# The banded half's turnings placed between items of the last projection chunk of an encoder kernel

### Which function is being tuned?

```python
def token_mixer(h, w_in, sink, g_oa, g_ob, w_out, cos, sin):
    n, S, _ = h.shape
    cuts = [D_A, D_A + D_KV_A, D_A + 2 * D_KV_A, D_A + 2 * D_KV_A + D_B, D_A + 2 * D_KV_A + 2 * D_B]
    qa, ka, va, qb, kb, vb = jnp.split(h @ w_in, cuts, axis=-1)
...
    oa, _ = banded_attention(qa, ka, va, WINDOW_A, S, sink)
    oa = rms_norm(oa.reshape(n, S, D_A).astype(h.dtype), g_oa)
...
    ob = dilated_mixture(qb, kb, vb)
    ob = rms_norm(ob.reshape(n, S, D_B).astype(h.dtype), g_ob)
    return jnp.concatenate([oa, ob], axis=-1) @ w_out
...
    for l in range(DEPTH):
        x = x + token_mixer(rms_norm(x, g_mix[l]), w_in[l], sink_a[l], g_out_a[l], g_out_b[l], w_out[l], cos, sin)
        x = x + cross_attention(rms_norm(x, g_cross[l]), mem, g_mem[l], w_cq[l], w_ckv[l], w_co[l])
        x = x + conv_ffn(rms_norm(x, g_ffn[l]), w_gu[l], conv_w[l], conv_b[l], w_down[l])
    return rms_norm(x, g_final)
```

### What was edited?

The B1 projection's last chunk (items from 48 on) gets the turnings between its items, two after every five from the fifth on, and the reload behind it. The woven list then covers steps 25 to 36 in place of 25 to 35, and the output projection's list covers steps 37 to 49 in place of 39 to 49.

```diff
--- before.py
+++ after.py
@@ -204,13 +204,23 @@
     return out
 
 
+def turned_beside(last):
+
+    out = []
+    for i, step in enumerate(last):
+        out.append(step)
+        k, part = divmod(i - 4, 5)
+        if 0 <= k < KD // 2 and part in (0, 2):
+            out.append([turn_items("out", k)[part // 2]])
+    return out + [[("unspill", 0)]]
+
+
 def beside_last_stage():
 
-    out = [[item] for k in range(KD // 2) for item in turn_items("out", k)] + [[("unspill", 0)]]
     late = [[("memload", b, TURNED) for b in range(3)]]
     late += [[item] for k in (KD // 2, KD // 2 + 1) for item in turn_items("out", k)]
     late += [[("scale", "mem", b)] for b in range(3)] + [[("square", "ob0", t)] for t in range(NT)]
-    return out, weave_steps(first_half_out(), late)
+    return weave_steps(first_half_out(), late)
 
 
 def mem_keys():
@@ -318,10 +328,9 @@
     a, b = len(units("A")) // 2 + OVER, (len(units("A")) + len(units("B0"))) // 2 + OVER
     items += weave(steps[:a], side[:-3] + spread(side[-3:], third[:SOONER], 3))
     oa = [[("square", "oa", t)] for t in range(NT)] + [[("rstd", "oa", part)] for part in range(4)]
-    items += weave(steps[a:b - 1], spread(oa, third[SOONER:], 3))
-    turned, beside = beside_last_stage()
-    items += weave(steps[b - 1:b + 2], turned)
-    items += weave(steps[b + 2:], beside)
+    side = spread(oa, third[SOONER:2 * 3 * KD], 3) + turned_beside(third[2 * 3 * KD:])
+    items += weave(steps[a:b], side)
+    items += weave(steps[b:], beside_last_stage())
 
     turn = [("t", "mem", b, half) for b in range(NM) for half in range(2)]
     beside = [turn_items("out", 6), turn_items("out", 7) + [("rstd", "ob"), ("unspill", 1), ("memload", 3, TURNED)]]
```

### Where does the old version spend its time?

How to read it: one execution, slowest core, us unless ns; L and a number is a source line. 1 busy time by engine, 2 the same in 40 slices (tenths; PEclk the granted TensorE clock), 3 DMA queues, 4 the chain that set the end, 5 groups by cost and what they waited for, 6 DMA issues and landing times. The chain is left out here.

```text
span 2277.9 us, 36510 instructions
## 1 busy us (share of the span) xinstructions
PE 2184.5 (96%) x13528; PEld 1920.3 (84%) x13528; DVE 1096.9 (48%) x2157; ACT 630.9 (28%) x1562; POOL 937.9 (41%) x1090
## 2 busy tenths in 40 slices
PE   7999989999999999999999999999999999999997
PEld 7989977887888888888898988789878888888885
DVE  3575655436554145225356665554364532451352
ACT  3455354234211011001044554433342100110012
POOL 3312203452455456555442122135334554555554
PEclk9999989999999999999999999899999999999998
DMA  5200111220122221222241000122111211122212
GB/s 218 69 20 29 38 66 66 74 74 29 48 65 65 65 65 55 66 64 64 65 148 38 29 29 29 65 84 75 56 38 57 65 65 57 64 64 65 65 57 91
DMA packets 41988, 144.86 MB, mean 64 GB/s; under 512 B 4880, under 2 KB 5136, under 8 KB 41616
## 3 DMA queue, kind: packets, MB, share of 16 engines
q1 hardware_dynamic: 34560, 119.02, 16.5%
q10 hardware_dynamic: 7312, 24.21, 3.0%
HBM read 133.78 MB, written 9.44 MB: 63 GB/s over the span
## 5 line engine op out<-in xcount | busy, mean ns | idle before, releaser
L752 POOL CAST w_hi<-w_landed_tile 128x1024 fp32r<-128x1024 f32 x216 | 224.8, 1041 | 1302.5 <-PE ps L802 1290.2
L756 POOL TENSOR_TENSOR w_lo<-w_landed_tile,w_hi 128x256 fp32r<-128x256 f32 x864 | 705.4, 846 | 17.3
L802 PE MATMUL ps<-x_turned,w_hi 128*128 128x512 f32 (+1 forms) x3072 | 666.8, 339 | 3.7 <-DVE regions L1474 1.9
L802 PEld LDWEIGHTS ps<-x_turned,w_hi 128*128 128x128 f32 x3072 | 523.1, 188 | 106.5 <-issue 5.4
L802 PE MATMUL ps<-w_hi,x_turned 128*128 128x256 f32 (+1 forms) x2304 | 541.8, 318 | 13.2 <-ACT scratch L1228 6.8
L802 PEld LDWEIGHTS ps<-w_hi,x_turned 128*128 128x128 f32 x2304 | 387.0, 191 | 38.0 <-issue 9.3
L802 PE MATMUL ps<-x_turned,w_lo 128*128 128x512 f32 (+1 forms) x1536 | 394.3, 338 | 0.0
L802 PE MATMUL ps<-w_hi,regions 128*128 128x512 f32 (+1 forms) x1312 | 374.7, 369 | 0.0
L802 PE MATMUL ps<-w_lo,x_turned 128*128 128x256 f32 (+1 forms) x1152 | 357.3, 310 | 0.0
L802 PEld LDWEIGHTS ps<-w_hi,regions 128*128 128x128 f32 x1312 | 238.7, 188 | 42.0 <-issue 0.7
L1278 ACT ACTIVATE scratch<-scratch 128x768 f32<-128x768 f32 x44 | 37.3, 848 | 838.2 <-DVE scratch L1544 838.2
(11 more groups left out here) (93 smaller groups left out, 2060.9 us busy)
## 6 DMA issues: line engine op xcount, KB each, us to landing
w_landed_tile<-weights_dram SPq DMA_DIRECT2D x216, 512.0 KB, 3.5
x_hbm<-x_residual ACTq DMA_DIRECT2D x2, 3072.0 KB, 13.3
x_residual<-x_hbm ACTq DMA_DIRECT2D x4, 1536.0 KB, 8.7
rows<-mem_in_dram ACTq DMA_DIRECT2D x8, 512.0 KB, 4.7
scratch<-mem_in_dram ACTq DMA_DIRECT2D x8, 512.0 KB, 6.6
x_residual<-x_in_dram SPq DMA_DIRECT2D x12, 256.0 KB, 6.3
gain<-gains_dram ACTq DMA_DIRECT2D x3, 512.0 KB, 13.3
out<-x_residual ACTq DMA_DIRECT2D x6, 256.0 KB, 3.7
```

What stands on the lines that cost most here:

```text
L752: nc.gpsimd.tensor_copy(W_HI[:, s, :], W_IN[:, s, :]).then_inc(w_rounded, 1)
L756: ins = nc.gpsimd.tensor_tensor(W_LO[:, s, c], W_IN[:, s, c], W_HI[:, s, c].bitcast(F32), ALU.subtract)
L802: ins = pe.matmul(dst, lhsT, rhs, start=start, stop=stop, skip_group_check=True)
```

### How long did it take before?

| what | value |
|---|---|
| median of 3 runs | 2280.18 us (2277.67 to 2286.99) |
| span of the profiled execution | 2277.9 us |
| TensorE matmul (PE) busy | 2184.5 us, 96% |
| VectorE (DVE) busy | 1096.9 us, 48% |
| GpSimd (POOL) busy | 937.9 us, 41% |
| ScalarE (ACT) busy | 630.9 us, 28% |

### What was expected?

TensorE was taken to bound the kernel, busy 96% of the span. Of 27.3 us lost in the three attention steps about 7 come back, so 20 us are gained: 2260 us, between 2250 and 2275.

### Did it help?

The kernel needs nearly the same time, 0.41% less.

The changed kernel takes 2270.0 us (median of four runs, 2267.36 to 2276.52) against 2281.22 us before (four runs). The medians differ by 11.2 us, 0.5%, where 20 us were forecast; the ratio estimated from all runs is 0.9959, with a 95% interval of 0.9943 to 0.9975, that is 0.4% faster.

What follows compares the result with a forecast made beforehand.

Steps and rivals of the forecast that it cites:

- Where the path is: TensorE, busy 96% of the span, bounds the kernel; three attention steps wait and run at clock 0.72 and 0.63.
- The bound of 27.3 us: Most the change could gain in the three attention steps: 11.9 us lost in one layer, 15.4 in the second.
- The first of the three steps: Keeps only two projection items and one turning, so a softmax wait of perhaps 1.5 to 2 us per layer stays.
- The failed step: Output projection's items, and those beside them, spread over thirteen steps instead of eleven: 1.5 to 2 us more per layer.
- the clock should then stay at 1.0: With turnings behind projection matmuls and output-projection work in the last two of three steps, TensorE's clock stays full.
- The strongest way to the other side: Thinner filling in both stages leaves short waits every step, clock falls to half: 2290 us; slower had chance 0.05.

Runs made afterwards that it cites:

- second profile: The changed kernel itself run once more, nothing altered, beside the other follow-up kernels on the same chip: 2272.83 us (ten runs), ratio 0.9960 to the kernel before.

### Why was the prediction right in direction and wrong in size?

**The main cause.** The change gained 11.2 us (2281.22 to 2270.0) and not 20, because it moved TensorE's waits instead of removing them. In the three turning steps (36 to 38) TensorE's idle time fell from 14.0 to 2.5 us, both layers together; from step 39 to the end of the banded half's output projection it rose from 8.3 to 19.1 us. From step 24 on it is 30.7 us before and 30.9 us after, so what was gained is clock. The new waits come from the layout of the earlier output projection. Its items go in row pairs, four items that fill two banks, and two pairs now end in steps in which ScalarE has a head group to gather, with the next pair's first matmul right behind. That matmul needs the banks which ScalarE's two copies free, and ScalarE does a gather, two exponentials and a sum of squares first. TensorE waited 4.9 us per layer for the copies (1.2 before) and 2.4 us for the like additions of the second half (none before), and its granted clock fell to half behind all four waits for the copies in one profile and behind three of them in the other. With two projection items beside each step, so that a pair ends one step before the next begins, the kernel took 2249.45 us. With only the sum of squares moved behind the copies, it took 2263.14.

**Where the path is.** The prediction said that TensorE bounds the kernel, but waits in the three turning steps and runs there at reduced clock. That held: steps 36 to 38 went from 26.5 and 28.4 us to 18.3 us in the first profile (18.3 and 19.8 in the second), and the clock in the stretches read before (290 to 314 and 1414 to 1444 us) from 0.72 and 0.63 to 1.00.

**The bound of 27.3 us.** It came from busy time multiplied by the granted clock over 290 to 314 and 1414 to 1444 us, and was called the bound of the gain. As a bound it was too low: the kernel with two items a step gained 32.9 us (2282.36 to 2249.45). The new order also reaches the stretch behind, where the kernel before waited 1.2 us per layer for copies and ran the second layer's step 39 at reduced clock (8.23 us against 6.38 in the first); the rest of the excess is not placed. As a measure of the loss in the stretches it was of the right size.

**The first of the three steps.** It was said to keep a wait of 1.5 to 2 us for softmax, because only two projection items and one turning fill it. It takes 5.44 us in nearly all profiles (9.22 before), and its one wait for turned probabilities is 1.25 us. This term was slightly too large.

**The failed step: "the output projection's items ... are spread over thirteen steps instead of eleven ... I put 1.5 to 2 us more per layer".** The term was mis-sized, and its mechanism was wrong. Thinness costs nothing that can be seen: with 16 items of the output projection beside them, where the changed kernel has 15, steps 39 to 46 take 51.29 us at full clock when the pairs' ends are placed apart, while in the changed kernel they take 58.44 to 66.29. Per layer the new waits behind freed banks are 7.3 us against 1.2, so 12.2 us for both layers where 3 to 4 were allowed. With it failed the step "the clock should then stay at 1.0": it did in the turning steps, but for one layer of the second profile, and not behind the new waits, which costs 4.4 us in one profile and about 13 in the other. The prediction counted items per step and never laid the new order of ScalarE beside TensorE's, though the list fixes both.

**How far the sum closes.** The changed kernel's second profile, 2266.5 us, less the 2247.0 us of two items a step is 19.5 us, of which 19.0 lie between step 24 and the end of the output projection. TensorE's idle time there differs by 12.3 us (four waits for copies make 9.8, four for additions 4.8; two waits of 1.3 us that only the kernel with two items has go off). Half clock over steps 41 to 43 costs 4.4 (windows of 27 us at 0.94 and 28 us at 0.90, so 27 x 0.06 + 28 x 0.10), and two single steps at reduced clock, one in each kernel, cancel at 1.5 us each. That is 16.7; the other 2 to 3 us are not placed.

**The third projection's stretch** (the input projection for B1, steps 24 to 35). The prediction charged nothing for the turnings between its items. At full clock the steps grew by 1.8 and 1.6 us, but most of that is work moved in (two projection items went out and seven turnings came): TensorE is busy 87.0 us against 85.8, and idle only 0.6 and 0.3 us more. Three of the turnings stand right behind the turned probabilities, which use the same two banks, and wait 0.7 to 0.95 us; other waits of this stretch went. In some profiles one stretch at reduced clock came on top, and step 33 took 9.54 us and not 8.0.

**The strongest way to the other side** was that short waits in every step bring the clock to half over the longer stretch, for 2290 us. The part about the clock happened, on a smaller scale and behind two long waits per layer, not in every step: the changed kernel's windows had 0.93 and 0.79, that is about 6.7 and 20 us at half clock, worth 3 and 10 us. By the section "A second HAM failure mode: psum-queue depth-cycling" of the Trainium skill's page "TensorE: Matmul & The Clock Gate", frequent short pauses between groups of matmuls that cycle through banks can make the clock swing between its two levels. The traces here agree in part: the clock fell behind waits for banks, but behind one long pause at a time, of 2.4 and 2.5 us. Behind the waits of 1.6 and 1.7 us that were left when the sum of squares was moved, the clock stayed at 1.00 in all four places; but in some profiles it fell in steps 33 and 36, behind waits of 0.7 and 1.25 us, so the length of one wait does not settle it.

**Which half of the change earned it.** With the turnings moved but the output projection begun at its old step the kernel took 2269.93 us, the same as with both. The early begin was worth about as much as its placement lost. With both pairs still ending in gather steps but the next pair begun a step later (2262.76 us), no wait for the copies is left; the waits for the additions stay, and one of 2.6 us is new, for GpSimd's splitting of a weight tile. So distance is shown to remove the wait whichever the step. That the gather step lengthens it where there is no distance (2.4 us against at most 1.4 in even steps) is shown for one part, the sum of squares, which took 0.8 us of the wait with it when it was moved; the gather's own share was not measured. What also stays open: no run took the third projection's extra step back by itself.

### What carries over to other kernels?

Where one list orders all engines, moving a stage by a step or two also moves its bank handovers against the other engines' periodic work. Lay the engine that frees a bank beside the one that wants it and put the handover a step before the next use; in this kernel the smallest form of this was one item of ScalarE put behind the freeing copies, not ahead of them. Two items beside each step keep the ends of pairs of four in every second step; 24 items woven evenly over thirteen steps let them drift. When waits are taken out of one stretch, add up the idle time of the whole stage: here it only moved.

### What did the runs show of the hardware that was not expected?

- The same program, with waits equal to a tenth of a microsecond in two profiles, was granted half clock for different lengths in them. Ten runs of the changed kernel span 2266.4 to 2275.5 us, at mean clocks from 0.995 down to 0.991, and the order of the times is nearly that of the clocks. Without the long waits the spread was smaller: four runs of the kernel with two items a step lie within 2247.0 and 2250.2 us at 0.996 to 0.997.
- ScalarE's copies started only when all that stood before them in its order was done, though their banks had been complete for 1.7 us. The page "Perfetto Trace Analysis" of the Trainium skill, section "Tensor Engine Instruction (MATMUL, LD_WEIGHTS)", calls ScalarE's queue a strict FIFO; the traces agree, by 2.40 us that became 1.61 when one item was put behind.
- A weight tile's handover is nearly as tight as a bank's: with items of the projection moved by one place, TensorE waited 1.9 and 2.6 us for GpSimd's splitting, though GpSimd is busy only 41% of the span in the kernel before.
